# One encoder layer on eight cores: the sample tile moved from first to last in the token mixer, and a new order of calls on all engines

## What was changed

- The tiles are renumbered. The four prompt blocks come first and the sample tile (now tile 16) is block 4, alone. The first half of the channel mixer holds tiles 0 to 7, the second 8 to 16, so the first unit waits for 8 tiles and not 9.
- `pool_a` issues the position-mixing weights and the identity, then w_in's parts 1 and 3, the gate weights, and parts 0 and 2. No memset is waited for ahead of the block-diagonal weights: the host lays them out with their zeros (128 x 4 x 128), and each is one DMA. 13 small DMAs become 7.
- The sample's `gvb`, `bvb`, `vf` and `vo` move to other buffers: `gvb` and `bvb` to `bc`, loaded late, `vf` and `vo` to slot 2 of `xio`. The third slot of w_up then waits for the store of `vns`.
- The squares of both norms go to `hnT`, `hn2T` or the staging tile as scratch and no longer to `xnb`, so they don't wait for transposes of earlier tiles; for blocks 2 and on the first square waits for the projections of block k-2.
- The logarithm and exponential of `rg` are two calls, and those of a unit's first step and its gelu too. w_up's loads inside the first 18 units have calls of their own.
- The lists of all five engines, `NORM_SEQ` and `RING_SEQ` are in a new order.

```diff
-HIN = {0: 2, 1: 5, 2: 6, 3: 7, 4: 8}
+HIN = {0: 1, 1: 2, 2: 3, 3: 4, 4: 7}
+SMP = 4
-BLK = [[0], [1, 2, 3, 4], [5, 6, 7, 8], [9, 10, 11, 12], [13, 14, 15, 16]]
-TILES = [list(range(1, 9)), list(range(9, 17)) + [0]]
+BLK = [[0, 1, 2, 3], [4, 5, 6, 7], [8, 9, 10, 11], [12, 13, 14, 15], [16]]
+TILES = [list(range(0, 8)), list(range(8, 17))]
...
     def pool_ws():
-        pool.wait_ge(v_zero, 3)
-        pool.dma_start(out=wsP[0:64, :, :], in_=wst_d[0:64, :, :]).then_inc(m_ws, 16)
-        pool.dma_start(out=wsP[64:128, :, 64:128], in_=wst_d[64:128, :, 64:128]).then_inc(m_ws, 16)
-        for o in (0, 64):
-            pool.dma_start(out=wsS[o:o + 64, :, o:o + 64], in_=wst_d[0:64, :, 0:64]).then_inc(m_ws, 16)
...
+        pool.dma_start(out=wsP[:, :, :], in_=wsp_d[:, :, :]).then_inc(m_ws, 16)
+        pool.dma_start(out=wsS[:, :, :], in_=wss_d[:, :, :]).then_inc(m_ws, 16)
...
     def pool_wri():
-        pool.wait_ge(v_zero, 5)
-        for o in (0, 64):
-            pool.dma_start(out=wr_bd[o:o + 64, :, o:o + 64], in_=wr_d[o:o + 64, :, :]).then_inc(m_wri, 16)
-            pool.dma_start(out=wi_bd[o:o + 64, :, o:o + 64], in_=wi_d[o:o + 64, :, :]).then_inc(m_wri, 16)
+        pool.dma_start(out=wr_bd[:, :, :], in_=wr_d[:, :, :]).then_inc(m_wri, 16)
+        pool.dma_start(out=wi_bd[:, :, :], in_=wi_d[:, :, :]).then_inc(m_wri, 16)
...
     def pool_a():
+        pool_ws()
         pool_ident()
-        pool_ws()
         pool_win(1)
-        pool_win(0)
+        pool_win(3)
         pool_wri()
         pool_tp(0, 0)
-        pool_win(2)
-        pool_win(3)
+        pool_win(0)
         pool_tp(0, 1)
...
     def pe_a():
+        pe_c1()
+        pe_c2()
         pe_norm(1, 0)
-        pe_c1()
         pe_norm(1, 1)
-        pe_c2()
+        pe_norm(1, 2)
+        pe_norm(1, 3)
         pe_xa(0, 0)
         pe_xa(0, 1)
-        pe_v(0, 0)
         pe_xa(0, 2)
...
-            pe.wait_ge(v_hn2, 9)
+            pe.wait_ge(v_hn2, 8)
...
     def act_sq1(k, s):
-        if n >= 2:
-            act.wait_ge(p_tr, n - 1)
-        act.activation(out=xnb[n % 2][:, :], in_=xi[t % NXI], func=AF.Square, accum_out=SM(k, "ssq1", s)).then_inc(a_s1, 1)
+        if k > 1 and s == 0:
+            act.wait_ge(p_g, 4 * (k - 1))
+            act.wait_ge(p_u, 4 * (k - 1))
+            act.wait_ge(p_xa, 4 * (k - 1))
+            act.wait_ge(p_v, tiles_of(k - 2)[-1] + 1)
+        act.activation(out=hnT[k % 2][:, :, s * 128:(s + 1) * 128], in_=xi[t % NXI].rearrange("p (a b) -> p a b", a=8),
+                       func=AF.Square, accum_out=SM(k, "ssq1", s)).then_inc(a_s1, 1)
```

More of the change, by code:

```diff
@@ L274, in gv_no @@
     def gv_no(k, g):
[L275 removed]
+        return 2 * k + g + 1
     def bank(kind, k, i):
@@ L314, in sp_a @@
     def sp_a():
-        sp_load(2)
+        sp_load(0)
         sp_gpre()
         sp_load(1)
-        sp_load(0)
+        sp_load(2)
+        sp_load(3)
+        sp_load(4)
         sp_cst()
-        sp_load(4)
-        sp_load(3)
-        sp_gvb()
+        sp_load(5)
+        sp_load(6)
         sp_load(7)
-        sp_load(5)
-        sp_vns()
-        sp_load(6)
+        sp_load(8)
         sp_gains()
-        sp_load(8)
+        sp_load(9)
         sp_load(10)
-        sp_load(9)
-        sp_store(0)
-        sp_h2(0)
+        sp_load(11)
         sp_load(12)
[L334 to L338, removed]
         sp_load(13)
         sp_load(14)
+        sp_store(0)
+        sp_store(1)
+        sp_store(2)
+        sp_store(3)
+        sp_load(15)
         sp_load(16)
+        sp_store(4)
+        sp_store(5)
         sp_store(6)
         sp_store(7)
-        sp_store(5)
-        sp_load(15)
         sp_store(8)
+        sp_h2(8)
+        sp_store(9)
         sp_store(10)
-        sp_store(9)
         sp_h2(9)
-        sp_store(11)
-        sp_store(12)
         sp_h2(10)
         sp_h2(11)
+        sp_store(11)
+        sp_gvb()
         sp_h2(12)
-        sp_store(15)
+        sp_vns()
+        sp_store(12)
         sp_store(13)
+        sp_h2(13)
         sp_store(14)
-        sp_h2(13)
         sp_h2(14)
-        sp_store(16)
         sp_h2(15)
         sp_h2(16)
+        sp_store(15)
+        sp_store(16)
     def sp_program():
@@ L458, in pool_wup, with pool_wup_first @@
         pool.dma_start(out=wup[j % 3][:, :, :].rearrange("p a b -> p (a b)"), in_=wup_d[j, :, :]).then_inc(m_wup[j % 3], 16)
-    def pool_wup_first():
+    def pool_wup_first(j):
         pool.wait_ge(v_xn, NORM[(1, 16)] + 1)
-        for j in range(3):
-            pool_wup(0, j)
+        if j == 2:
+            pool.wait_ge(m_vns, 16)
+        pool_wup(0, j)
     def pool_wdn(j):
@@ L473, in pool_unit @@
         if p == 0:
-            if 0 < j < 22:
+            if 0 < j < 22 and (h == 1 or u >= LATE):
                 pool_wup(h, j + 2)
@@ L663, in pe_xa @@
         pe.wait_ge(v_hn1, tiles_of(k)[-1] + 1)
-        if k < 2 and ct == 0:
+        if k == 0 and ct == 0:
             pe.wait_ge(m_win[1], 16)
@@ L669, in pe_u @@
         pe.wait_ge(v_hn1, tiles_of(k)[-1] + 1)
-        if k < 2 and hd == 0:
+        if k == 0 and hd == 0:
             pe.wait_ge(m_win[2], 16)
@@ L801, in pe_a @@
         pe_g(1, 2)
+        pe_ri(1, 0)
+        pe_ri(1, 1)
+        pe_wo(0, 0)
+        pe_v(1, 2)
+        pe_v(1, 3)
+        pe_norm(1, 9)
+        pe_wo(0, 1)
+        pe_s(1, 0)
+        pe_g(1, 3)
+        pe_u(1, 0)
         pe_ri(1, 2)
-        pe_g(1, 3)
+        pe_wo(0, 2)
         pe_ri(1, 3)
+        pe_s(1, 1)
+        pe_s(1, 2)
+        pe_norm(1, 10)
+        pe_s(1, 3)
+        pe_u(1, 1)
+        pe_u(1, 2)
         pe_u(1, 3)
+        pe_norm(1, 11)
         pe_v(2, 0)
+        pe_v(2, 1)
@@ L828, in pe_a @@
-        pe_s(2, 1)
-        pe_u(2, 0)
-        pe_norm(1, 9)
-        pe_s(2, 2)
-        pe_wo(1, 3)
+        pe_norm(2, 1)
+        pe_norm(2, 2)
+        pe_ri(2, 1)
+        pe_v(2, 2)
+        pe_v(2, 3)
+        pe_wo(1, 0)
+        pe_s(2, 0)
+        pe_g(2, 0)
+        pe_g(2, 1)
         pe_g(2, 2)
         pe_g(2, 3)
-        pe_norm(2, 1)
+        pe_norm(2, 3)
+        pe_ri(2, 2)
+        pe_wo(1, 1)
+        pe_ri(2, 3)
+        pe_u(2, 0)
+        pe_s(2, 1)
+        pe_s(2, 2)
@@ L869, in pe_a @@
+        pe_g(3, 3)
+        pe_ri(3, 0)
+        pe_norm(2, 5)
+        pe_ri(3, 1)
+        pe_wo(2, 0)
+        pe_norm(2, 6)
+        pe_wo(2, 1)
+        pe_norm(1, 16)
+        pe_ri(3, 2)
+        pe_ri(3, 3)
+        pe_wo(2, 2)
+        pe_norm(2, 7)
+        pe_v(3, 0)
+        pe_norm(2, 8)
+        pe_v(3, 1)
+        pe_v(3, 2)
+        pe_v(3, 3)
+        pe_wo(2, 3)
+        pe_norm(2, 9)
+        pe_xa(4, 0)
+        pe_s(3, 0)
         pe_s(3, 1)
-        pe_s(3, 2)
         pe_u(3, 0)
@@ L894, in pe_a @@
-        pe_wo(3, 1)
-        pe_xa(4, 1)
-        pe_g(4, 0)
-        pe_wo(3, 2)
-        pe_xa(4, 2)
-        pe_g(4, 1)
-        pe_xa(4, 3)
-        pe_ri(4, 0)
+        pe_u(3, 3)
+        pe_xa(4, 1)
+        pe_ss(3, 1)
+        pe_norm(2, 10)
+        pe_xa(4, 2)
+        pe_xa(4, 3)
+        pe_ss(3, 0)
+        pe_ri(4, 0)
+        pe_ri(4, 1)
+        pe_g(4, 0)
+        pe_g(4, 1)
+        pe_g(4, 2)
+        pe_g(4, 3)
+        pe_v(4, 0)
+        pe_wo(3, 0)
         pe_s(4, 0)
-        pe_ri(4, 1)
@@ L1176, in act_a @@
         act_sq1(0, 0)
+        act_r1(0, 0)
+        act_sq1(0, 1)
+        act_r1(0, 1)
+        act_sq1(0, 2)
+        act_r1(0, 2)
+        act_sq1(0, 3)
+        act_lam()
+        act_r1(0, 3)
         act_sq1(1, 0)
-        act_r1(0, 0)
         act_r1(1, 0)
@@ L1200, in act_a @@
         act_gate(0, 2)
+        act_gate(0, 3)
+        act_ri(0, 0)
+        act_ri(0, 1)
+        act_ex(0, 0)
+        act_ex(0, 1)
+        act_mu(0, 0)
+        act_rv(0, 0)
+        act_rv(0, 1)
+        act_vn(0, 0)
+        act_vn(0, 1)
+        act_vn(0, 2)
+        act_vn(0, 3)
+        act_xa(1, 0)
+        act_ri(0, 2)
+        act_ex(0, 2)
+        act_ri(0, 3)
+        act_ex(0, 3)
+        act_mu(0, 1)
         act_sqb(0, 0)
-        act_xa(1, 0)
-        act_xa(1, 1)
-        act_gate(0, 3)
-        act_ri(0, 2)
         act_sqb(0, 1)
         act_sq1(2, 0)
-        act_xa(1, 2)
-        act_ri(0, 3)
-        act_ex(0, 2)
-        act_ex(0, 3)
-        act_mu(0, 1)
-        act_r1(2, 0)
-        act_rv(1, 0)
-        act_rg(0, 1)
-        act_vn(1, 0)
+        act_rgl(0, 1)
+        act_r1(2, 0)
+        act_rge(0, 1)
+        act_sqa(0, 0)
+        act_sqa(0, 1)
+        act_xa(1, 1)
+        act_sq1(2, 1)
+        act_rv(1, 0)
+        act_r1(2, 1)
+        act_rgl(0, 0)
+        act_rge(0, 0)
+        act_vn(1, 0)
+        act_vn(1, 1)
+        act_xa(1, 2)
+        act_xa(1, 3)
+        act_sq1(2, 2)
+        act_gate(1, 0)
+        act_gate(1, 1)
+        act_gate(1, 2)
+        act_ri(1, 0)
+        act_ri(1, 1)
+        act_ex(1, 0)
+        act_post(0, 0)
+        act_ex(1, 1)
+        act_mu(1, 0)
         act_rv(1, 1)
-        act_vn(1, 1)
         act_vn(1, 2)
         act_vn(1, 3)
```

(324 more changed lines are left out.)

679 lines of the change are left out of this document (270 added, 409 removed), and 40 rows, old and new, of tables (NORM_SEQ, RING_SEQ).

## The computation

```python
def layer(x, h0, conv_prev, ffn_prev, reset_first, ...):
    hn = rmsnorm(x, g_pre1)
    z = hn @ w_in                       # 1024 -> 2048: gate_a, xa, u, v
    xa_c, new_conv = causal_dwconv(xa, conv_prev, w_conv_a, b_conv_a)   # width 4
    h, h_last = rg_lru(xa_c, h0, w_r, b_r, w_i, b_i, lam, reset_first)  # scan over tokens
    ya = rmsnorm(h * jax.nn.gelu(gate_a), g_out_a)
    vn = layernorm(v, g_v, b_v)
    yb = rmsnorm(spatial_gate(u, vn, w_s, b_s), g_out_b)  # 128x128 position mixing
    mix = jnp.concatenate([ya, yb], axis=-1) @ w_o
    x = x + rmsnorm(mix, g_post1)
    hn2 = rmsnorm(x, g_pre2)
    up = hn2 @ w_up                     # 1024 -> 6144
    upc, new_ffn = causal_dwconv(up, ffn_prev, w_conv_f, b_conv_f)      # width 3
    f = (jax.nn.gelu(upc[..., :D_FF]) * upc[..., D_FF:]) @ w_down       # 3072 -> 1024
    x = x + rmsnorm(f, g_post2)
    return x, h_last, new_conv, new_ffn, vn
```

## Baseline

| | us |
|---|---|
| median of 3 runs | 896.46 (894.41 to 896.99) |
| profiled execution, span of the slowest core | 899.0 |
| spans of the 8 cores | 890.6 to 899.0 |
| PE busy | 791.6 (88%) |
| DVE busy | 576.0 (64%) |
| ACT busy | 516.7 (57%) |
| POOL busy | 231.8 (26%) |

### Profiler output for the unedited kernel

How to read it: one execution, slowest core, us unless ns; L and a number is a source line. 1 busy time by engine, 2 the same in 40 slices (tenths; PEclk the granted TensorE clock), 3 DMA queues, 4 the chain that set the end, 5 groups by cost and what they waited for, 6 DMA issues and landing times.

```text
span 899.0 us, 15909 instructions; the slowest of 8 cores (890.6 to 899.0 us)
## 1 busy us (share of the span) xinstructions
PE 791.6 (88%) x4918; PEld 455.0 (51%) x4918; DVE 576.0 (64%) x1011; ACT 516.7 (57%) x948; POOL 231.8 (26%) x308
## 2 busy tenths in 40 slices
PE   0588689579669779789999999999999999999995
PEld 0354234234334345556666644457777777754442
DVE  2569768868877877878888811138778877841111
ACT  1559748747947978957776611146666666641111
POOL 3310011001002013345555410014444444420100
PEclk9999799789999999999999999999999999999998
DMA  9990127325206727776777483333343344203333
GB/s 181 198 218 27 24 83 188 76 42 139 73 4 120 138 46 157 147 142 122 136 127 130 80 199 51 58 57 51 69 71 56 64 71 69 51 9 47 50 58 57
DMA packets 33331, 82.84 MB, mean 92 GB/s; under 512 B 13856, under 2 KB 14304, under 8 KB 32352
## 3 DMA queue, kind: packets, MB, share of 16 engines
q0 software_dynamic: 16656, 55.91, 38.8%
q1 hardware_dynamic: 16592, 25.91, 9.2%
HBM read 99.27 MB, written 20.62 MB: 133 GB/s over the span
## 4 chain that ended last, share of the span: by engine, by line
PE 76%; ACT 6%; DVE 6%; issue 5%; DMA 5%; POOL 0%; DVEq 0%; ACTq 0%; SPq 0%; POOLq 0%
PE ps L994 34%; PE ps L1028 20%; PE ps L647 7%; PE ps L727 7%; PE ps L998 2%; DMA sb_r<-w_in 2%; PE ps L658 2%; DMA sb_xio<-x 2%; DVE sb_arena L1683 1%; PE ps L638 1%; DVE sb_arena L1511 1%; PE ps L989 1%; PE ps L714 1%; DMA h<-sb_hn2T 1%; ACT sb_arena L1099 1%
## 5 line engine op out<-in xcount | busy, mean ns | idle before, releaser
L994 PE MATMUL ps<-sb_hn2T,sb_xio 128*128 128x343 bf16 (+1 forms) x2304 | 352.7, 310 | 7.6 <-DVE sb_arena L1977 4.5
L1977 DVE SCALAR_TENSOR_TENSOR sb_arena<-ps,sb_cst,sb_arena 128x341 f32<-128x341 f32 (+2 forms) x576 | 305.5, 590 | 60.8 <-ACT sb_arena L1433 60.4
L994 PEld LDWEIGHTS ps<-sb_hn2T,sb_xio 128*128 128x128 bf16 x2304 | 221.9, 98 | 117.0 <-issue 9.7
L1433 ACT ACTIVATE sb_arena<-ps,sb_cst 128x341 f32<-128x341 f32 (+2 forms) x288 | 187.3, 655 | 114.3 <-PE ps L998 44.3
L505 POOL TENSOR_TENSOR sb_arena<-sb_arena 128x342 bf16<-128x342 f32 x144 | 131.2, 914 | 205.7 <-ACT sb_arena L1414 152.3
L1028 PE MATMUL ps<-sb_r,sb_arena 128*128 128x512 bf16 x816 | 176.4, 379 | 0.0
L1028 PEld LDWEIGHTS ps<-sb_r,sb_arena 128*128 128x128 bf16 x816 | 79.8, 98 | 95.9
L2003 DVE SCALAR_TENSOR_TENSOR sb_bc<-ps,sb_smf,sb_bc 128x1024 f32<-128x1024 f32 x17 | 21.8, 1283 | 155.4 <-ACT sb_smf L1460 155.4
L647 PE MATMUL ps<-sb_arena,sb_r 128*128 128x512 bf16 (+1 forms) x480 | 101.0, 368 | 6.1 <-ACT sb_arena L1089 1.8
L1455 ACT ACTIVATE sb_xio<-ps 128x1024 bf16<-128x1024 f32 x17 | 17.4, 1024 | 142.5 <-PE ps L1028 142.5
L1414 ACT ACTIVATE sb_arena<-sb_arena 128x342 f32<-128x342 f32 x144 | 71.8, 498 | 4.9 <-DVE sb_arena L1977 4.8
(11 more groups left out here) (125 smaller groups left out, 663.6 us busy)
## 6 DMA issues: line engine op xcount, KB each, us to landing
sb_xio<-w_up POOLq DMA_DIRECT2D x48, 512.0 KB, 5.5
sb_xio<-x SPq DMA_DIRECT2D x17, 512.0 KB, 7.4
sb_xio<-x POOLq DMA_DIRECT2D x17, 512.0 KB, 6.1
y<-sb_xio SPq DMA_DIRECT2D x17, 512.0 KB, 4.4
y<-sb_bc POOLq DMA_DIRECT2D x17, 512.0 KB, 5.4
sb_r<-w_down POOLq DMA_DIRECT2D x12, 512.0 KB, 7.3
sb_r<-w_in POOLq DMA_DIRECT2D x4, 1024.0 KB, 17.0
h<-sb_hn2T SPq DMA_DIRECT2D x9, 256.0 KB, 4.2
```

What stands on the lines that cost most here:

```text
L994: m = pe.matmul(bk[:, 0:n + 2], lhsT=wup[j % 3][:, kt, hb * 128:(hb + 1) * 128], rhs=hn2T[:, kt, t0:t0 + n + 2], start=(kt == 0), stop=(kt ...
L1433: act.activation(out=acc[:, 0:nq], in_=B[BANK[u] + i][:, 0:nq], func=AF.Identity, scale=C("wcf", 1, cc * 3), bias=C("bcf", 1, cc)).then_in ...
L1977: dve.scalar_tensor_tensor(out=acc[:, 0:nq], in0=bk[:, tap:tap + nq], scalar=C("wcf", 1, cc * 3 + tap), in1=acc[:, 0:nq], op0=ALU.mult, op ...
```

## Expected

The prediction sought its gain in PE's 98 us of idle time before 420 us, with the start bound by DMAs and the middle by call order and waits: 896.5 - 8 - 8 - 1 = about 880 us, range 860 to 898.

## Timing with the edit

Faster: a run takes 1.1% less time than it did.

| | before | after |
|---|---|---|
| median, us | 896.44 (894.41 to 896.99) | 886.38 (885.31 to 887.64) |
| ratio | | 0.9886 (95% interval 0.9869 to 0.9904) |
| profiled execution, slowest core, us | 899.0 | 884.9 |

What follows compares the result with a forecast made beforehand.

Steps and rivals of the forecast that it cites:

- The stretch from 420 us on has almost nothing to give: From 420 us on: PE is busy 469.63 of 479 us, so almost nothing can be gained there.
- The wide projections begin near 28 us instead of 49.66, and 8 us of that reach the end: Start, DMA-bound: w_in's parts 1 and 3 ahead and four x tiles first bring wide xa near 28 us; 8 us counted.
- The bound of the middle is the order of calls, and it gives 8 us: From 60 to 330 us: no engine is full, call order and waits between engines bound it; 8 of 16 us taken.
- The ceiling: From 60 to 330 us: a better order could reach perhaps 83% DVE, 254 us instead of 270.
- The sample tile's short tail beside the channel units gives 0 to 3 us: Up to 420 us: sample last, first unit needs 8 tiles; perhaps 3 of 9 us idle removed, 1 us counted.
- The risk: Middle: new lists meet waits; five of 3 us beyond the start's 8 us gain give 904 us; slower has chance 0.16.

## Looking back

### Why the prediction held, and where its steps were wrong

The main cause of the measured 10.1 us is the new order of calls, which lets the four prompt blocks follow each other every 48 to 56 us instead of every 66 to 74 us; from the first to the last pair of scans the stretch is 43.7 us shorter (225.3 to 181.6). With the prompt blocks put back in the old order, and the sample tile still last, this stretch took 231.4 us and the kernel 946.8 us, 60.4 us more than with the new order. The other half of the change, the sample tile at the end and the new lists there, gives nearly all of it back: from the last pair of scans to the first down-projection the stretch grew by 47.6 us, and with the old order of the blocks it was 55.1 us longer than before. The first prompt scan comes 17.8 us earlier; 17.8 and 43.7 less 47.6 are 13.9 us in the two profiled executions (14.1 measured there, 10.1 in the medians). The old order without the sample's calls is a list that nobody tuned, so 60.4 us is what the order is worth against that list and not against the best old one.

- *The stretch from 420 us on has almost nothing to give.* Right: from the first down-projection on, 384.8 us before and 384.6 us after.
- *The wide projections begin near 28 us instead of 49.66, and 8 us of that reach the end.* The begin was misread on both sides. The row of 48 matmuls at 49.66 us mixes the sample's narrow matmuls with wide ones. PE's rows by shape of the kernel before, from 52 to 52.4 us and then from 52.4 to 52.8 us, have the first wide one (512 columns) in the second:

```profile
L647 PE MATMUL ps<-sb_arena,sb_r 128*128 128x128 bf16 x7 | 1.0, 314 | 0.0
```

```profile
L647 PE MATMUL ps<-sb_arena,sb_r 128*128 128x128 bf16 x7 | 0.8, 267 | 0.0
L647 PE MATMUL ps<-sb_arena,sb_r 128*128 128x512 bf16 x1 | 0.4, 379 | 0.0
```

After, it came at 36.5 us: the setup products, waiting 13.9 us for the smallest weights, stood ahead of the first norm, and an x buffer was free late. With the setup put behind the first norm and behind the fourth tile's root it came at 29.1 us and the kernel took 880.5 us. The first prompt scan came 17.8 us earlier, more than the 8 us counted. But those 8 us were to come out of PE's idle time, and that step failed: ahead of the first prompt scan PE is idle for 34.8 us, as before (35.6 us), and what went is 17.0 us of PE's work, above all the sample tile's, which now stands at the end. A delay at the start is passed on: with w_in's old order PE waited 14.7 us and the kernel took 900.1 us, 13.7 us more.
- *The bound of the middle is the order of calls, and it gives 8 us.* The mechanism was right, and the size was wrong by a factor of five (43.7 us between the scans; 49.8 us against the old order with the sample last, at nearly the same work). The ceiling was set at a DVE share of 83%; between the scans it reached 89%, and its 11 us less work in the stretch added to that. PE's granted clock rose there too, from 0.92 to 0.96 of full speed, and no run separates that from the order.
- *The sample tile's short tail beside the channel units gives 0 to 3 us.* This step failed. The end is not free: its stretch takes 47.6 us more. Of that, 11.1 us are one chain of list positions: with the load of the sample's gain rows moved up in SP's list the kernel took 875.3 us, and PE's wait of 12.8 us was gone. With seven of eight steps of the sample's products left out as well, about 10 us of PE's work by estimate, the kernel took 880.2 against 875.3 us, so PE's amount of work isn't what holds the end; TensorE's granted clock was lower then (0.973 against 0.982 of full speed), and how much that took back stays open. What is left, about 36 us, fits the vector engine, which does 24 us more in this stretch (192.4 against 168.2) and is 77 to 81% busy in it; that is argued and not shown. Nor is it shown how much of it is the tile's place and how much the new lists of the end, which no run puts back.
- *The risk was the third w_up slot, waiting for the store of vns, and w_in's later parts.* The slot cost GpSimd 1.7 us and PE waited for no part of w_in. The same buffers' other wait, for the gain rows, was the one that cost.
- The predicted 880 us came within 6.4 us by luck, because wrong terms nearly cancelled: as lengths of stretches the middle was 36 us and the start 10 us too small a gain, and at the end 48.6 us of loss were missing.

The Trainium skill, on the page Perfetto Trace Analysis, section Optimization Strategy, says to look for the gaps between slices on the engine of interest, for the semaphore that blocks it and for the instruction that raises it. The trace agrees: followed back over ACT, GpSimd and SP, PE's gap of 12.79 us led to the one line whose move gave 11.1 us.

Open: whether the new order with the sample tile first would keep both the pace of the blocks and the short end; it wasn't tried. How much the scratch for the squares gives wasn't tried either: the new lists issue several squares ahead of the transposes that `xnb` would make them wait for, so it can't be put back alone.

### What to carry to other kernels

Where lists of calls are fixed, cut both traces at events that both have (here the scans and the first down-projection), not at equal times: a gain of 61 us at the last scan and a loss of 48 us behind it would otherwise look like one small gain. A late helper load in one engine's list can hold another engine's list, which holds a third; when something small moves to another buffer, look at what stands behind its new wait on each queue. And a small block of work that is moved beside an engine that is full isn't free there, and what it leaves behind is a gain only as far as idle time goes: taken out of the start it left PE's idle time there at 35 us.

### What the runs showed of the hardware that I had not expected

GpSimd's scaling of a 128x512 block took 1700 ns on average after and 864 ns before, for the same instruction and shape. In the runs with the new order the average lies between 1624 and 1771 ns, with the blocks in the old order at 984 ns. Rows of the changed kernel, GpSimd first and then DVE (start us, us, what):

```profile
90.71 0.76 POOL L440 TENSOR_SCALAR sb_arena<-sb_arena,sb_cst 128x512 f32<-128x512 f32 x1 [16.93 <-ACT sb_arena L1090]
96.52 4.95 POOL L440 TENSOR_SCALAR sb_arena<-sb_arena,sb_cst 128x512 f32<-128x512 f32 x1 [5.05 <-ACT sb_arena L1090]
101.46 1.70 POOL L440 TENSOR_SCALAR sb_arena<-sb_arena,sb_cst 128x512 f32<-128x512 f32 x1
```

```profile
94.78 2.07 DVE L1715 SCALAR_TENSOR_TENSOR sb_arena<-sb_arena,sb_cst 128x512 bf16<-128x512 f32 x3
96.77 4.06 DVE L1617 SCALAR_TENSOR_TENSOR sb_arena<-sb_arena,sb_cst 128x512 f32<-128x512 f32 x6
```

The instruction takes 0.76 us where DVE is not in such a run of operations. The one that starts at 96.52 us takes 4.95 us, while DVE runs six multiply-adds on two inputs from SBUF without a pause, from 96.77 to 100.83 us, and it ends 0.6 us behind the last of them. The next one, behind the run, takes 1.70 us. DVE waited 7.8 us in all for these results after and 12.1 us before, so it waits less for them than before, slow as they are. The Trainium skill says on the page SBUF — State Buffer, section SBUF: two separate sides, that the two engines share one pair of ports, held for a whole instruction, and that a DVE operation with two SBUF inputs takes part in that. The trace agrees, as far as 0.76 us alone and 4.95 us beside such a run go.
